# Normalised products that read their operand before the root: a two-layer streaming encoder step

### What is the reference?

```python
def rmsnorm(x, g):
    y = x * lax.rsqrt(jnp.mean(x * x, axis=-1, keepdims=True) + NORM_EPS)
    return y * g
def modulate(h, shift, scale):
    return h * (1 + scale[:, None, :]) + shift[:, None, :]
def sq_relu_mlp(h, w1, w2):
    return jnp.square(jax.nn.relu(h @ w1)) @ w2          # 2048 -> 8192 -> 2048
def shared_latent(x, cs, pos, W):
    h = modulate(rmsnorm(x, W['kv_norm_g']), mod[:, :D_MODEL], mod[:, D_MODEL:])
    kv = h @ W['kv_wd']                                   # 2048 -> 512 + 64
    ckv = rmsnorm(kv[..., :KV_RANK], W['kv_lat_g'])
    kpe = rope(kv[..., KV_RANK:], pos)
    return ckv, kpe
...
# layer 0: norm, modulate, RWKV mixing, residual; norm, modulate, MLP, residual; then shared_latent(x)
# layer 1: norm, modulate, cq = rmsnorm(h @ wdq), latent attention, residual; norm, modulate, MLP, residual
# final rmsnorm
```

### What was edited?

For the four products the operand is now residual times gain, without the root: `ah` and `al` hold `gs * x`, made beside the last group of the stage before and the first slots of the product itself. The shift vectors (prompt and sample) are two further columns of `ah` and `al`, so the moving operand is 290 wide and `W @ shift` comes out as columns 288 and 289 of the accumulator. The sum of squares is one product at the sixth slot. The eviction multiplies the accumulator by the reciprocal root (a row held in `work[:, 6]`, with ones in the two extra columns), and ScalarE adds the shift columns as a bias. Chunks 1 to 3 of each MLP read the fully normalised operand as before; it is made beside `m2_0_0` and `m2_1_0`. `kvd`'s slots are reordered: four of the main part, one of the rotary part, four main, one rotary. The dummy products at the three boundaries are gone, and some strip sums of layer 1 change places.

```diff
+TW = T + 2
+        self.wide = TW if name in ("m1_0_0", "kvd", "wdq", "m1_1_0") else T
-        ah = sb("ah", [P, KB, T], "AH", dt=F32R)
-        al = sb("al", [P, KB, T], "AL", dt=F32R)
+        ah = sb("ah", [P, KB, TW], "AH", dt=F32R)
+        al = sb("al", [P, KB, TW], "AL", dt=F32R)
...
 # ScalarE: the operand's high part; VectorE makes al = gs * x - ah in the same way
+            def shift_columns(i, a, b):
+                act.wait_ge(mod_ready, NORM_MOD[i][3])
+                sh = NORM_MOD[i][0]
+                nc.scalar.activation(ah[:, a:b, T:TW], mod[:, sh + a:sh + b, :], ACT.Copy).then_inc(unscaled_hi, 1)
+            def unscaled_pair(i, p, before=None):
+                act.wait_ge(gs_done, GAINED[i] + 4)
+                if before is not None and before.src == "A":
+                    reader_done(act, before, p)
+                for b in (2 * p, 2 * p + 1):
+                    residual_done(act, i, b)
+                    for z, cols in ((0, slice(0, TP)), (1, slice(TP, T))):
+                        nc.scalar.activation(ah[:, b, cols], x[:, b, cols], ACT.Copy, scale=gs[:, b, z:z + 1]).then_inc(unscaled_hi, 1)
+            def first_group(i):
+                def make(p):
+                    if p < 4:
+                        unscaled_pair(i, p + 4, BY[RESIDUAL[i]])
+                    if p == 5:
+                        norm_root(i)
+                return make
...
 # beside the slots of the stage before (last group) and of m2_0_0, m2_1_0
+                if s.name in AGAIN:
+                    if i % 3 == 1:
+                        norm_pair(AGAIN[s.name])(2 * it + i // 3)
+                    return
+                if it == 3:
+                    if i == 3:
+                        shift_columns(UNSCALED[s.name], 0, KB)
+                    if i >= 4:
+                        for p in (2 * i - 8, 2 * i - 7):
+                            unscaled_pair(UNSCALED[s.name], p, s)
...
 # evictions: VectorE, then ScalarE
+            def rooted(m):
+                return nc.vector.tensor_tensor(workw[:, m, :], PS[:, m, 0:TW], workw[:, 6, :], ALU.mult)
+                        for z, cols in ((0, slice(0, TP)), (1, slice(TP, T))):
+                            ins = nc.scalar.activation(work[:, m, cols], work[:, m, cols], ACT.Relu,
+                                                       bias=workw[:, m, T + z:T + z + 1])
+                        nc.scalar.activation(bh[:, 4 * it + m, :], work[:, m, :], ACT.Square).then_inc(sqhi_done, 1)
+                        nc.scalar.activation(work[:, 4 + m % 2, :], work[:, m, :], ACT.Square).then_inc(hid_sq, 1)
...
 # TensorE
-                            if name == "m1_0_0" and p == 0:
-                                keep_clock(14)
-                        if isinstance(it, int) and it == 0 and p == 0 and name in ("m1_0_0", "m1_1_0"):
-                            first_slot(s, xh, xl)
-                        else:
-                            gemm_slot(s, it, p, xh, xl)
+                        if isinstance(it, int) and it == 0 and p == 5 and name in ("m1_0_0", "m1_1_0"):
+                            whole_square(N_MLP0 if name == "m1_0_0" else N_MLP1)
+                        gemm_slot(s, it, p, xh, xl)
+            def whole_square(i):
+                pe.wait_ge(sum_ready, SUM0[i] + 1)
+                mm(PS[:, 6, 0:T], con[:, ONES_D:ONES_D + P], work[:, 6, :], start=True, stop=True).then_inc(sq_used, 1)
-            sum_square(N_MLP0)
-            sum_square(N_KV)
-            keep_clock(14)
+            for n, p in enumerate((0, 1, 2, 3, None, 4, 5, 6, 7, None)):
+                if n == 5:
+                    whole_square(N_KV)
+                if p is not None:
+                    gemm_slot(s, 0, p, ah, al, n)
+                    continue
...
-            sum_square(N_MLP1)
-            keep_clock(24)
```

More of the change, by code:

```diff
@@ L68 @@
 NVEC = KAG + KB
-IDENT, ONES_D, ONES_Q, BD1, BD64 = [P * i for i in range(5)]
-MASK_S = 5 * P
+IDENT, ONES_D, ONES_Q, BD1 = [P * i for i in range(4)]
+MASK_S = 4 * P
 MASK_I = MASK_S + C
@@ L149, in plan @@
         s.a0 = a0
[L150 to L153, removed]
+        if s.name in ("kvd", "wdq"):
+            gd, free = gd + 3, [f + 1 for f in free]
         elif s.epi:
@@ L191 @@
 SQ0 = [sum(SQUARES[:i]) for i in range(9)]
-TAKEN = [5 if i in SUMMED else n for i, n in enumerate(SQUARES)]
+TAKEN = [(5 if i == N_FIN else 1) if i in SUMMED else n for i, n in enumerate(SQUARES)]
 USED0 = [sum(TAKEN[:i]) for i in range(9)]
@@ L295, in trunk @@
         xx = sb("xx", [P, KB, T], "V")
-        work = sb("work", [P, 7, T], "WORK")
+        workw = sb("work", [P, 7, TW], "WORK")
+        work = workw[:, :, 0:T]
         arow = sb("arow", [P, 256], "SPARE")
@@ L727, in epi @@
                                              PS[:, m, 0:T], ACT.Copy).then_inc(bank_free[m], 1)
+                elif s.epi == "relu2" and s.wide == TW:
+                    for m in banks:
+                        i = s.hid0 + 4 * it + m
+                        act.wait_ge(bank_free[m], it + (s.free0[m] + 1))
+                        for z, cols in ((0, slice(0, TP)), (1, slice(TP, T))):
+                            ins = nc.scalar.activation(work[:, m, cols], work[:, m, cols], ACT.Relu,
+                                                       bias=workw[:, m, T + z:T + z + 1])
+                        ins.then_inc(shifted, 1)
+                        act.wait_ge(shifted, 4 * it + m + 1 + (24 if s.hid0 else 0))
+                        nc.scalar.activation(bh[:, 4 * it + m, :], work[:, m, :], ACT.Square).then_inc(sqhi_done, 1)
+                        if i >= 2:
+                            act.wait_ge(b_ready, i - 1)
+                        nc.scalar.activation(work[:, 4 + m % 2, :], work[:, m, :], ACT.Square).then_inc(hid_sq, 1)
                 elif s.epi == "relu2":
@@ L776, in modulate @@
                         act.wait_ge(a_ready, BY[NORM_MOD[i][4]].a0 + b - 1)
-                    dst = (work[:, 4 + b % 2, 0:TP],)
-                for z, cols in ((0, slice(0, TP)), (1, slice(TP, T)))[:len(dst)]:
+                    dst = (work[:, 4 + b % 2, 0:TP], work[:, 4 + b % 2, TP:T])
+                for z, cols in ((0, slice(0, TP)), (1, slice(TP, T))):
                     nc.scalar.activation(dst[z], x[:, b, cols] if to_h else work[:, 2 + b % 2, cols], ACT.Identity,
@@ L781, in modulate @@
                 if not to_h:
[L782 to L783 removed]
                     act.wait_ge(mod_done, modulated(i, b))
[L785 to L786 removed]
+                    nc.scalar.activation(ah[:, b, 0:T], work[:, 4 + b % 2, :], ACT.Copy).then_inc(nhi_done, 1)
             def norm_pair(i):
@@ L949, in _, with shift_out @@
             gemm("o", "m1_0_0")
-            norm_root(N_MLP0)
             for c in range(4):
-                gemm(f"m1_0_{c}", f"m2_0_{c}", norm_pair(N_MLP0) if c == 0 else None)
+                gemm(f"m1_0_{c}", f"m2_0_{c}", first_group(N_MLP0) if c == 0 else None)
                 gemm(f"m2_0_{c}", f"m1_0_{c + 1}" if c < 3 else "kvd")
-            norm_root(N_KV)
-            s = BY["kvd"]
+            def shift_out(s, dst):
+                for m in range(4):
+                    act.wait_ge(bank_free[m], s.free0[m] + 1)
+                    for z, cols in ((0, slice(0, TP)), (1, slice(TP, T))):
+                        ins = nc.scalar.activation(dst[:, m, cols], work[:, m, cols], ACT.Identity,
+                                                   bias=workw[:, m, T + z:T + z + 1])
+                    ins.then_inc(shifted, 1)
@@ new lines, in squared @@
+            def squared(src, done):
+                for m in range(4):
+                    act.wait_ge(shifted, done + m + 1)
+                    nc.scalar.activation(work[:, m, :], src[:, m, 0:T], ACT.Square).then_inc(sq_ready, 1)
+            s = BY["kvd"]
+            for j in range(s.hoist, s.per):
+                split(s, j)
+                if j < 6:
+                    unscaled_pair(N_KV, j + 2)
+                elif j == 7:
+                    norm_root(N_KV)
+                elif j > 7:
+                    act.wait_ge(slot_used, s.q0 + 5)
+                    if j == 8:
+                        shift_columns(N_MIX1, 0, KB // 2)
+                    for p in (2 * j - 16, 2 * j - 15):
+                        unscaled_pair(N_MIX1, p)
@@ L958, in _ @@
+            act.wait_ge(S["cache_in"], 112)
+            nc.scalar.activation(kyh[:, :, TP:TP + PAST], cache[:, :, 0:PAST], ACT.Copy).then_inc(S["cachehi"], 1)
+            for j in range(BY["wdq"].hoist):
+                split(BY["wdq"], j)
+            shift_out(s, lat)
+            act.wait_ge(slot_used, s.q0 + 10)
+            shift_columns(N_MIX1, KB // 2, KB)
+            s = BY["wdq"]
             for p in range(KB // 2):
-                norm_pair(N_KV)(p)
+                if p < 4:
+                    unscaled_pair(N_MIX1, p + 4)
@@ L960, in _ @@
                 if p + s.hoist < s.per:
                     split(s, p + s.hoist)
```

(169 more changed lines are left out.)

153 lines of the change are left out of this document (66 added, 87 removed).

### What did one profiled run look like?

How to read it: one execution, slowest core, us unless ns; L and a number is a source line. 1 busy time by engine, 2 the same in 40 slices (tenths; PEclk the granted TensorE clock), 3 DMA queues, 4 the chain that set the end, 5 groups by cost and what they waited for, 6 DMA issues and landing times. The chain is left out here.

```text
span 3276.5 us, 81582 instructions
## 1 busy us (share of the span) xinstructions
PE 3178.9 (97%) x32100; PEld 2978.9 (91%) x32100; DVE 2072.3 (63%) x3570; ACT 1377.6 (42%) x2180; POOL 129.3 (4%) x245
## 2 busy tenths in 40 slices
PE   7899998998999999999999999999999999999998
PEld 3699987777889999999999889998999999999998
DVE  4544536776468778778788866555578865444455
ACT  2333425665353334333343654334454334343342
POOL 0000000110000000000000000000000000000000
PEclk9999999999999999999999999999999999999999
DMA  9878750001878888888777433442456755455453
GB/s 395 307 274 295 274 188 21 22 22 55 337 259 306 306 296 304 306 298 306 264 242 255 155 118 97 137 140 92 142 191 228 252 175 167 163 164 166 161 167 119
DMA packets 182923, 668.87 MB, mean 204 GB/s; under 512 B 21367, under 2 KB 21537, under 8 KB 182209
## 3 DMA queue, kind: packets, MB, share of 16 engines
q1 hardware_dynamic: 155808, 570.49, 49.2%
q0 software_dynamic: 26912, 95.47, 8.9%
HBM read 661.79 MB, written 4.09 MB: 203 GB/s over the span
## 5 line engine op out<-in xcount | busy, mean ns | idle before, releaser
L714 ACT ACTIVATE sb_whi<-sb_raw 128x1024 fp32r<-128x1024 f32 x778 | 811.5, 1057 | 1099.8 <-PE ps L2003 790.8
L1134 DVE TENSOR_TENSOR sb_wlo<-sb_raw,sb_whi 128x1024 fp32r<-128x1024 f32 x778 | 943.2, 1222 | 518.2 <-ACT sb_whi L714 516.5
L2003 PE MATMUL ps<-sb_ah,sb_whi 128*128 128x288 f32 x2688 | 468.0, 296 | 4.7 <-DVE sb_al L1340 2.5
L2003 PE MATMUL ps<-sb_ah,sb_wlo 128*128 128x288 f32 x2688 | 465.4, 295 | 0.0
L2003 PE MATMUL ps<-sb_al,sb_whi 128*128 128x288 f32 x2688 | 465.1, 294 | 0.0
L2003 PEld LDWEIGHTS ps<-sb_ah,sb_whi 128*128 128x128 f32 x2688 | 391.6, 188 | 14.3 <-issue 13.4
L2003 PEld LDWEIGHTS ps<-sb_al,sb_whi 128*128 128x128 f32 x2688 | 393.2, 188 | 0.0
L2003 PEld LDWEIGHTS ps<-sb_ah,sb_wlo 128*128 128x128 f32 x2688 | 393.1, 188 | 0.0
L1972 PE MATMUL ps<-sb_ah,sb_whi 128*128 128x288 f32 x1040 | 313.6, 302 | 8.2 <-DVE sb_al L1340 4.5
L1973 PE MATMUL ps<-sb_ah,sb_wlo 128*128 128x288 f32 x1040 | 307.5, 296 | 0.0
L1974 PE MATMUL ps<-sb_al,sb_whi 128*128 128x288 f32 x1040 | 306.9, 295 | 0.0
(11 more groups left out here) (326 smaller groups left out, 4553.2 us busy)
## 6 DMA issues: line engine op xcount, KB each, us to landing
sb_raw<-stream SPq DMA_DIRECT2D x1070, 512.0 KB, 4.5
sb_strip<-strips POOLq DMA_DIRECT2D x156, 512.0 KB, 5.0
sb_crow<-crow POOLq DMA_DIRECT2D x8, 512.0 KB, 5.2
sb_x<-xT SPq DMA_DIRECT2D x1, 2304.0 KB, 16.1
sb_x<-xT POOLq DMA_DIRECT2D x1, 2304.0 KB, 10.2
yT<-sb_x SPq DMA_DIRECT2D x4, 576.0 KB, 2.8
sb_lwa<-lw POOLq DMA_DIRECT2D x16, 130.0 KB, 2.4
sb_lwg<-lw POOLq DMA_DIRECT2D x16, 130.0 KB, 2.4
```

The source lines that it names most:

```text
L714: nc.scalar.activation(whi[:, q % SPL, :], raw[:, n, :], ACT.Copy).then_inc(hi_ready, 1)
L1134: nc.vector.tensor_tensor(wlo[:, q % SPL, :], raw[:, n, :], whi[:, q % SPL, :], ALU.subtract).then_inc(lo_ready, 1)
L2003: ins = mm(PS[:, m, 0:T], w[:, n % SPL, a:a + P], z[:, 2 * p + j, :], start=False, stop=False)
```

### What were the times without the change?

| | |
|---|---|
| time, median of 3 runs | 3276.63 us (3274.47 to 3277.03) |
| profiled execution, its span | 3276.5 us |
| TensorE busy | 3178.9 us, 97% |
| VectorE / ScalarE busy | 2072.3 us, 63% / 1377.6 us, 42% |
| products (L1972 to L1974, L2003), mean of one, overlapping | 294 to 302 ns |
| dummy products (L2066) at the three boundaries | 3.39 us at 950.04, 3.29 us at 1831.70, 5.52 us at 2433.14 |
| products of the adaptive vectors in the first gap | 0.50 us at 945.24, 1.91 us at 948.20 |
| TensorE waiting for the low part `al` of a normalised block (L1340), 1826 to 1905 us | 4.5 us in 4 waits |
| the same, 940 to 985 us and 2425 to 2475 us | 1.1 us and 1.4 us |
| granted TensorE clock | 0.99 to 1.00 nearly everywhere; 0.94 from 1869 to 1898 us |

### Did it help?

The edit hardly moved the run time (+0.3%).

The changed kernel takes 3286.89 us (median of 8 runs, 3283.09 to 3290.68) against 3276.92 us for the kernel before, measured beside it: a ratio of 1.003, interval 1.0021 to 1.0039. It is 10 us slower; 3254 us was forecast. The profiled execution is 12.6 us longer, 3289.1 us.

The account below looks back on a forecast made before the run. It took the bound to be stretches at the norms where TensorE's next product cannot start; gross 26.5 us won, less 1.8 for columns and 2 for lag, net 23, gives 3254 us, 3245 to 3264 in eight cases of ten.

Parts of the forecast that it names:

- The gaps at the norms: Around all four norms, stretches where the next product cannot start would shrink, winning 26.5 us gross.
- the first MLP: Before the first layer's MLP, a 7.9 us gap keeps some 2.2 us of adaptive-vector products: 5 us and 1 us of waits won.
- the latents: From 1829.28 to the query product's last eviction at 1905.47, 76 us pass: up to 16 us to win, 12 taken.
- the last MLP: Before its first product, a 7.8 us gap keeps one 0.5 us sum product: 7.3 us and about 1 us of waits won.
- VectorE and ScalarE still have to evict in order there, so I take 12.: At the shared latent, in-order evictions limit the gain from up to 16 us to 12 us.
- The second norm: Beside the two first second-MLP products, some 12 us of VectorE work per layer fits 20 us idle; 2 us charged for lag.
- Two more columns: About 1,970 products get two columns more on 288, costing 1.8 us.
- The strongest way to slower: Some ten thousand products reading shared-operand rows 290 apart, if 4% slower, give back 53 us, ending near 3307 us; slower: 0.05.

### Why was the prediction wrong?

The forecast was 3254 us; the kernel took 3286.9 us against 3276.9 us. Its gross gain was right in sum, and its sum of costs was far too small.

**The cause.** The slower time comes mainly from the new eviction of the two first MLP products, by the order in which VectorE and ScalarE do it. Before, ScalarE freed an accumulator bank straight from TensorE's result. Now VectorE must first multiply by the root, and at a group's end its multiplications for banks 1 to 3 stand behind the low split of a coming weight slot (VectorE's `wlo`), which waits for that slot's high split (ScalarE's `whi`), which waits in ScalarE's queue for bank 0's bias, ReLU and two squares. In one such end bank 0 was evicted at 2547.55 us and bank 1 at 2551.68 us, and TensorE stood still for 2.51 us. In all, the eight groups that follow such an eviction grew from 214.2 to 248.4 us. With both splits placed ahead of the evictions, and nothing else changed, the kernel took 3269.6 us: 17 of the 33 us between forecast and measurement came back, TensorE's waits for that eviction in the last layer fell from 8.3 to 0.3 us, its waits for low splits and evictions in the first layer from 4.4 to 0.2 us, and the kernel was faster than before by a ratio of 0.9977 (0.9967 to 0.9986).

**The gaps at the norms, "gross 26.5 us".** Right: 26.2 us came back, 6.5 at the first MLP (6 forecast), 9.9 at the latents (12), 9.8 at the last MLP (8.3). The sum is closer than its parts, which is luck: the latents gave less, the last MLP more. The latents' figure also varies by execution: the two kernels with the splits placed first and rows 290 apart, whose code there is the same, won 12.6 us in their profiled executions, while in the changed kernel the granted clock fell to 0.51 behind the 2.6 us gap. The reading that held was to take the stretch between two stages and to leave in it only what has to stay.

**"VectorE and ScalarE still have to evict in order there, so I take 12."** The new eviction was thought of at the two latents only. The same kind of eviction ends the eight groups of the two wide first MLP products, and the sum had no term for it. This is the step that failed: a cost put at nothing, of which the order alone is worth 17 us. The total of VectorE's and ScalarE's busy time does not show it: VectorE's rose by 2.5 us in the whole run and ScalarE's by 36 us, and both stay far from full (63% and 43% of the span).

**The second norm, "2 us for lag".** Mis-sized: with it left out, so that chunks 1 to 3 read an operand without root and shift, the kernel took 3278.4 us, so it cost 8.5 us. The forecast held its 12 us of work per layer against 20 us of idle time in the stretch. But idle time of the whole stretch is not idle time where the work is put: slots 3 and 4 of the group beside it took 10.4 to 10.6 us where 6.4 us is usual. Late evictions are not the reason, for with the splits placed first the two slots still took 10.6 us. The changed kernel's timelines of ScalarE and VectorE show the two queues once more:

```profile
1084.06 0.91 ACT L849 ACTIVATE sb_work<-sb_work,sb_mod,sb_gs 128x256 f32<-128x256 f32 x2 [4.14 <-DVE sb_work L1455]
...
1086.62 2.93 ACT L731 ACTIVATE sb_whi<-sb_raw 128x1024 fp32r<-128x1024 f32 x3
```

```profile
1083.57 0.82 DVE L1455 TENSOR_TENSOR sb_work<-sb_x,sb_work 128x288 f32<-128x288 f32 x2
...
1088.27 1.22 DVE L1215 TENSOR_TENSOR sb_wlo<-sb_raw,sb_whi 128x1024 fp32r<-128x1024 f32 x1
```

ScalarE stands idle for 4.14 us until VectorE's first scaling (1083.57), and the next three high splits stand behind the norm in its queue (1086.62), so the next low split comes at 1088.27 and TensorE waits 2.4 us for it. That another place in the queues would mend this was not tried.

**Two more columns, 1.8 us.** Some 3 us: a group of wide products without waits took 28.17 us against 27.85 us before, 0.04 us on each of 82 slots. By their number the two columns would make a little over half of that; the rest is not explained, for with rows 292 apart such a group took no less, 28.23 us.

**The strongest way to slower, rows 290 elements apart costing 4%.** The spacing of the rows does count, and its size was more than ten times too large: groups on that operand took 29.98 us against 29.88 us from the first one on, 0.3%, some 4 us in all; with rows 292 apart and the splits placed first they took 29.84 us, and the kernel 3262.5 us. That less aligned rows are the reason is not shown.

**What stays open.** With the splits placed first and the second norm left out the kernel took 3263.6 us. The eight groups that follow the new evictions are then still 11 us longer than before, 8 of them in the last layer, where TensorE waits for low splits that follow the longer evictions. Whether ScalarE's four operations a bank, or the strip sums on VectorE beside them, are to blame was not separated.

### What carries over to other kernels?

When an eviction moves to another engine, follow that engine's queue at the end of one group by hand: what stands between two evictions, what that waits for, and whether the wait runs through an engine which itself waits for the first eviction. Such a loop costs time while every engine has idle time to spare, and moving work of no dependence ahead of it won back 17 us here. And price work that is "put beside" a stage by the idle time and the order of the queues at the slots where it is put, not by the idle time of the stage.

### What did the runs show of the hardware?

A short stop of TensorE can cost more than its length. After the idle 2.51 us the kernel as changed has these stretches (length, busy us and instructions of PE, granted clock, DMA share, GB/s), and these products on TensorE's timeline:

```profile
2552.20:2556.10 3.90, 3.90 (x19) 0.60 0.07 29
2556.10:2559.30 3.20, 3.20 (x27) 1.00 0.46 163
```

```profile
2552.60 0.44 PE L2124 MATMUL ps<-sb_bh,sb_wlo 128*128 128x288 f32 x1
2552.84 0.44 PE L2125 MATMUL ps<-sb_bl,sb_whi 128*128 128x288 f32 x1
...
2555.69 0.29 PE L2123 MATMUL ps<-sb_bh,sb_whi 128*128 128x288 f32 x1
2555.82 0.30 PE L2124 MATMUL ps<-sb_bh,sb_wlo 128*128 128x288 f32 x1
```

Products started 0.24 us apart at the lower clock (half of full speed, 1.2 GHz) and 0.13 us apart after it, so that slot took 7.36 us: 3.2 of work, 2.5 of waiting and 1.6 of slow clock. The granted clock shows this fall three times in the last layer's first MLP stretch of the changed kernel (at 2521, 2552 and 2569 us) and once in the first layer's (at 1091 us), behind stops of 1.9 to 2.5 us; at 1.6 us each, an estimate from the slot above, that is some 6 of the 34.2 us by which the eight groups behind the new evictions grew. Not every stop has this effect: after 2.45 us of idling at 2489.5 us the clock from 2491 to 2496 us was 1.00. With the splits placed first the falls in these two stretches are two (at 1081 and 2548 us), and with the second norm left out as well there is none. The Trainium skill, "TensorE: Matmul & The Clock Gate", section "Why this matters for your kernels", warns of idle gaps between bursts of products, which bring TensorE back to half its clock. The trace agrees that a stop does this, with the 0.60 above, a mean over both clocks; but the stops here were shorter than the gaps that the section warns of.

Products also depend a little on how far apart the rows of their moving operand lie. A group of 192 products on the shared operand, with the adaptive products beside it, took 29.88 us with rows 1152 bytes apart, 29.98 us with 1160 and 29.84 us with 1168. The Trainium skill, "SBUF — State Buffer", section "Specifications (TRN2)", gives lines of 16 bytes and a penalty for crossing into another; rows 1160 bytes apart begin in the middle of such a line every second time (the operand starts at a multiple of 32 bytes), the other two never do. The three groups above agree in direction, but the single products do not bear this reason out. With rows 1152 and 1160 bytes apart, starts of 288-wide products on even blocks, whose rows begin at a line, lay 131.85 and 132.34 ns apart; those on odd blocks, which begin in the middle with 1160, lay 133.44 ns apart in both (means over slots without a wait). And a 290-wide group took 28.17 us with 1160 and 28.23 us with 1168. What in the spacing makes the difference no run here shows.
